# RMS norm factors of a hybrid decoder trunk moved behind the turn and the projections

### What is the reference?

```python
def rmsnorm(x, g):
    y = x * rsqrt(mean(x * x, axis=-1, keepdims=True) + 1e-6)
    return y * g

for l in range(2):
    h = rmsnorm(x, g_mix[l])
    proj = h @ w_in[l]          # A q/k/v | B q/k/v | C c_q, c_kv, k_rope | 3 gates of 1024
    ...                         # three attentions y_a, y_b, y_c; C norms c_q and c_kv again
    g = sigmoid(gates)
    mix = g0 * (y_a @ w_a) + g1 * (y_b @ w_b) + g2 * (y_c @ w_c)
    x = x + mix @ w_out[l]
    h2 = rmsnorm(x, g_ffn[l])
    # peer: scores from h2 @ w_peer_q, top 16 of 8 heads = 128 picks per token,
    # each pick a row of 1024 gathered from peer_u (dot with h2) and one from peer_v (added)
    x = x + peer_ffn(h2, w_peer_q[l], sub_keys[l], peer_u[l], peer_v[l])
return rmsnorm(x, g_final)
```

### Which lines change?

For both norms of each stage, TensorE turns `xs` itself and not the normed row. The norm's weights lie with the model dimension on partitions (`gains`, made once by a load of 32 rows of 128 and one turn) and are multiplied in while the turned blocks leave PSUM: by VectorE (`turned_x`), and in the first turn of stage 1 by ScalarE in eight copies with a scale. 1 / rms (`rms`) is a scale per token in ScalarE's evacuation of each product. `hrow` as a normed row is gone; the normed row of the second norm is still made, by VectorE straight into `acc` (`normalised`), where ScalarE copied it before. The broadcast loads of `g_mix` are gone.

```diff
+        gainrow = sb("gainrow", [DEPTH * 2 * KC, P])
+        gains = sb("gains", [P, DEPTH, 2, KC])
+        rms = sb("rms", [P, 2])
...
 SyncE, start
-            sp.dma_start(gmix[:, :], bcast(g_mix[0])).then_inc(gmix_in, 16)
+            for l in range(DEPTH):
+                for j, vec in enumerate((g_mix, g_ffn)):
+                    at = (2 * l + j) * KC
+                    sp.dma_start(gainrow[at:at + KC, :], vec[l].rearrange("(c p) -> c p", p=P)).then_inc(gains_in, 16)
...
 SyncE, stage 2
-                    sp.dma_start(gmix[:, :], bcast(g_mix[1])).then_inc(gmix_in, 16)
...
 ScalarE, first part
-                for i in range(2):
-                    evac(s, HT0 + i, hT[:, 4 * i:4 * i + 4, :])
-                evac(s, PC, crow)
+                if s == 1:
+                    for i in range(2):
+                        ...
+                        for c in range(4):
+                            last = copy(hT[:, 4 * i + c, :], proj[b][:, c * P:(c + 1) * P], gains[:, 0, 0, 4 * i + c:4 * i + c + 1])
+                        last.then_inc(proj_free[b], 1)
+                norm = rms[:, 0:1]
+                act.wait_ge(rms_ready.sem, rms_ready.at(s, 0))
+                evac(s, PC, crow, scale=norm)
                 ...                              # and so for each projection of x
 ScalarE, second part
                 root(s, 3, 1)
-                for i in range(2):
-                    evac(s, H2T0 + i, hT[:, 4 * i:4 * i + 4, :])
                 if s == 0:
                     root(1, 0, 1)
+                act.wait_ge(rms_ready.sem, rms_ready.at(s, 1))
                 for i in range(2):
-                    evac(s, PQR0 + 2 * i, rowtmp[:, i, :])
+                    evac(s, PQR0 + 2 * i, rowtmp[:, i, :], scale=rms[:, 1:2])
                 ...
-                    act.wait_ge(pe_sum_used, 2 * s)
-                act.wait_ge(h2_ready.sem, h2_ready.at(s))
-                copy(acc[:, :], h2row[:, :]).then_inc(h2_copied.sem, 1)
...
 VectorE, first_norm
+                if s == 0:
+                    ...                          # gains out of PSUM
+                    turned_x(s, HT0, 0)
                 mean_square(stat[:, 0:1], xs[:, t, :], hrow[:, :], D).then_inc(mean_ready.sem, 1)
+                if s > 1:
+                    turned_x(s, HT0, 0)
                 dve.wait_ge(root_ready.sem, root_ready.at(s, 0))
-                link(V.reciprocal(stat[:, 8:9], stat[:, 4:5]))
-                V.scalar_tensor_tensor(out=hrow[:, :], in0=xs[:, t, :], scalar=stat[:, 8:9], in1=gmix[:, :],
-                                       op0=ALU.mult, op1=ALU.mult).then_inc(h_ready.sem, 1)
+                V.reciprocal(rms[:, 0:1], stat[:, 4:5]).then_inc(rms_ready.sem, 1)
+
+            def turned_x(s, use, j):
+                ...
+                for i in range(2):
+                    b = bank_of(s, use + i)
+                    dve.wait_ge(proj_ready.sem, proj_ready.at(s, use + i))
+                    V.tensor_tensor(hT[:, 4 * i:4 * i + 4, :], proj[b][:, :].rearrange("p (c t) -> p c t", c=4),
+                                    gains[:, l, j, 4 * i:4 * i + 4].unsqueeze(2).to_broadcast([P, 4, P]), ALU.mult)\
+                        .then_inc(proj_free[b], 1)
...
 VectorE, second part, after the two adds of w_out's product to xs
+                turned_x(s, H2T0, 1)
                 mean_square(stat[:, 0:1], xs[:, t, :], hrow[:, :], D).then_inc(mean_ready.sem, 1)
                 adds.part(ADDS[3])
                 dve.wait_ge(root_ready.sem, root_ready.at(s, 3))
-                link(V.reciprocal(stat[:, 8:9], stat[:, 4:5]))
-                V.scalar_tensor_tensor(out=h2row[:, :], in0=xs[:, t, :], scalar=stat[:, 8:9], in1=gffn[:, :],
-                                       op0=ALU.mult, op1=ALU.mult).then_inc(h2_ready.sem, 1)
+                V.reciprocal(rms[:, 1:2], stat[:, 4:5]).then_inc(rms_ready.sem, 1)
                 if s == 0:
+                    normalised(s)
                     first_norm(1)
                 adds.part(ADDS[4])
                 ...                              # routing
                 if s > 0:
                     adds.rest()
                     adds.sums()
+                    normalised(s)
+
+            def normalised(s):
+                ...
+                V.scalar_tensor_tensor(out=acc[:, :], in0=xs[:, t, :], scalar=rms[:, 1:2], in1=gffn[:, :],
+                                       op0=ALU.mult, op1=ALU.mult).then_inc(h2_copied.sem, 1)
...
 TensorE
-                pe.wait_ge(h_ready.sem, h_ready.at(s))
+                if s < TILES:
+                    pe.wait_ge(x_in, 16 * (s + 1))
+                else:
+                    pe.wait_ge(pe_sum_used, 2 * (s - TILES + 1))
                 ...
-                    transposes(s, HT0 + i, [hrow[:, c * P:(c + 1) * P] for c in range(4 * i, 4 * i + 4)])
+                    transposes(s, HT0 + i, [xs[:, t, c * P:(c + 1) * P] for c in range(4 * i, 4 * i + 4)])
                 ...
-                pe.wait_ge(h2_ready.sem, h2_ready.at(s))
-                for i in range(2):
-                    transposes(s, H2T0 + i, [h2row[:, c * P:(c + 1) * P] for c in range(4 * i, 4 * i + 4)])
+                for i in range(2):
+                    evacuated(s, WO0 + i)
+                    transposes(s, H2T0 + i, [xs[:, s % TILES, c * P:(c + 1) * P] for c in range(4 * i, 4 * i + 4)])
```

More of the change, by code:

```diff
@@ L178, in trunk @@
         xs = sb("xs", [P, TILES, D])
-        gmix = sb("gmix", [P, D])
+        gainrow = sb("gainrow", [DEPTH * 2 * KC, P])
+        gains = sb("gains", [P, DEPTH, 2, KC])
         gffn = sb("gffn", [P, D])
@@ L190, in trunk @@
         hT = sb("hT", [P, KC, P])
-        h2row = sb("h2row", [P, D])
+        rms = sb("rms", [P, 2])
         stat = sb("stat", [P, 16])
@@ L287, in trunk @@
         ffn_params = sem("ffn_params")
-        gmix_in = sem("gmix_in")
+        gains_in, gains_ps, gains_sb = (sem(n) for n in ("gains_in", "gains_ps", "gains_sb"))
+        gfinal_in = sem("gfinal_in")
         w_in_sem = [sem(f"w_in{i}") for i in range(W_SLOTS + len(W_KEPT) + W_EXTRA)]
@@ L296, in trunk @@
         proj_free = [sem("proj_free0"), sem("proj_free1")]
-        h_ready = mark("h_ready", 1)
+        rms_ready = mark("rms_ready", 2)
         mean_ready = mark("mean_ready", 4)
@@ L313, in trunk @@
         mix_ready = mark("mix_ready", 2)
-        h2_ready = mark("h2_ready", 1)
         h2_copied = mark("h2_copied", 1)
@@ L371, in dve_rows, with final_dst @@
             return 2 * PICKS * s - pe_rows(s) + phase * PICKS
+        def final_dst(t):
+            return hrow[:, :] if t == 0 else mixers[:, 0:D]
         block = ctx.enter_context(nc.Block())
@@ L468, in _ @@
                         sp.wait_ge(route_ready.sem, route_ready.at(s - 1, 1))
-                        sp.wait_ge(h2_ready.sem, h2_ready.at(s - 1))
+                        sp.wait_ge(h2_copied.sem, h2_copied.at(s - 1))
                         load_ffn_params(1)
                     load_weights(s, name)
-            sp.wait_ge(h_ready.sem, h_ready.at(STAGES - 1))
-            sp.dma_start(gmix[:, :], bcast(g_final)).then_inc(gmix_in, 16)
+            sp.wait_ge(h2_copied.sem, h2_copied.at(STAGES - 1))
+            sp.dma_start(gffn[:, :], bcast(g_final)).then_inc(gfinal_in, 16)
             for t in range(TILES):
                 sp.wait_ge(fin_row, t + 1)
-                sp.dma_start(out[t], (hrow if t == 0 else h2row)[:, :]).then_inc(out_written, 16)
+                sp.dma_start(out[t], final_dst(t)).then_inc(out_written, 16)
             sp.wait_ge(out_written, 16 * TILES)
@@ L540, in dense_first @@
                     root(s, 0, 1)
-                for i in range(2):
-                    evac(s, HT0 + i, hT[:, 4 * i:4 * i + 4, :])
-                evac(s, PC, crow)
+                if s == 1:
+                    for i in range(2):
+                        b = bank_of(s, HT0 + i)
+                        act.wait_ge(proj_ready.sem, proj_ready.at(s, HT0 + i))
+                        for c in range(4):
[4 more added lines that the diff above has]
+                evac(s, PC, crow, scale=norm)
                 if s == 0:
                     tables()
-                evac(s, AQR, rowtmp[:, 0, 0:A_HEADS * HD])
-                evac(s, AKR, rowtmp[:, 1, 0:A_HEADS * HD])
+                evac(s, AQR, rowtmp[:, 0, 0:A_HEADS * HD], scale=norm)
+                evac(s, AKR, rowtmp[:, 1, 0:A_HEADS * HD], scale=norm)
                 evac(s, AQT, qTA[:, :, :], scale=HD ** -0.5)
-                evac(s, AV, vA[:, t, :])
+                evac(s, AV, vA[:, t, :], scale=norm)
                 if s == 0:
@@ L556, in dense_first @@
                     root(s, 1, 2)
-                evac(s, BQR, rowtmp[:, 0, :])
-                evac(s, BKR, rowtmp[:, 1, :])
+                evac(s, BQR, rowtmp[:, 0, :], scale=norm)
+                evac(s, BKR, rowtmp[:, 1, :], scale=norm)
                 evac(s, BQT, qTB[:, :, :], scale=HD ** -0.5)
-                evac(s, BV, vB[:, t, :])
```

(52 more changed lines are left out.)

### What does the profiler show before the change?

The page is one execution under the profiler, slowest core; times in us unless marked ns, Lnnn a source line. Parts: engine busy times, 40 slices in busy tenths (PEclk is TensorE's granted clock), DMA queues, the critical chain, the costliest instruction groups (busy, mean ns, idle before and its releaser), DMA issues.

```text
span 1864.1 us, 11094 instructions
## 1 busy us (share of the span) xinstructions
PE 1122.4 (60%) x2766; PEld 502.3 (27%) x2766; DVE 1456.6 (78%) x2792; ACT 247.7 (13%) x553; POOL 981.1 (53%) x1028
## 2 busy tenths in 40 slices
PE   7988744655577676762667756765558740004655
PEld 4443422332232232331332222333324210001111
DVE  1133998998879983689878997399888999998777
ACT  2231111111011001111102100111202110001010
POOL 0000436555556762456555765155655767777774
PEclk9989977887799978886789987978679985556687
DMA  9946799999999999999999999999999999999997
GB/s 332 330 176 206 281 382 403 404 404 407 401 400 408 376 387 402 337 404 407 404 402 406 387 363 400 366 403 403 407 401 373 409 373 399 410 409 409 410 409 316
DMA packets 235890, 704.10 MB, mean 378 GB/s; under 512 B 19681, under 2 KB 38929, under 8 KB 235827
## 3 DMA queue, kind: packets, MB, share of 16 engines
q0 software_dynamic: 147456, 536.94, 73.3%
q1 hardware_dynamic: 88371, 166.46, 24.7%
HBM read 702.00 MB, written 1.32 MB: 377 GB/s over the span
## 4 chain that ended last, share of the span: by engine, by line
DMA 37%; DVE 35%; PE 16%; POOL 5%; issue 5%; ACT 1%; DVEq 0%; SPq 0%; POOLq 0%
DMA rows<-peer_u,index 15%; PE proj L1157 12%; DVE acc L716 10%; DVE rows L706 10%; DMA rows<-peer_v,index 10%; DMA weights<-w_in 8%; POOL rows L499 5%; DMA weights<-w_out 4%; PE proj L1147 2%; DVE gates L1057 1%; DVE gates L1058 1%; DVE gates L1055 1%; PE proj L1139 1%; DVE bestpos L1026 1%; DVE gates L1029 1%
## 5 line engine op out<-in xcount | busy, mean ns | idle before, releaser
L499 POOL DMA_INDIRECT rows<-peer_u,index x512 | 485.9, 949 | 567.9 <-DVE rows L706 284.4
L706 DVE SCALAR_TENSOR_TENSOR rows<-rows,acc 128x1024 f32<-128x1024 f32 x512 | 606.3, 1217 | 56.5 <-DMA rows<-peer_u,index 50.9
L499 POOL DMA_INDIRECT rows<-peer_v,index x512 | 495.0, 967 | 294.2 <-DVE acc L716 150.9
L1157 PE MATMUL proj<-weights,hT 128*128 128x512 f32 (+2 forms) x960 | 501.4, 680 | 92.1 <-DMA weights<-w_in 73.7
L716 DVE SCALAR_TENSOR_TENSOR acc<-rows,coef,acc 128x1024 f32<-128x1024 f32 x352 | 452.8, 1286 | 95.5 <-DMA rows<-peer_v,index 70.9
L1344 PE MATMUL psT<-rows,attention 128*128 128x512 f32 x304 | 187.7, 702 | 312.8 <-ACT attention L519 172.5
L1157 PEld LDWEIGHTS proj<-weights,hT 128*128 128x128 f32 x960 | 210.9, 228 | 352.5 <-issue 224.8
L1344 PE MATMUL psO<-rows,attention 128*128 128x512 f32 x304 | 173.1, 654 | 0.0
L1344 PEld LDWEIGHTS psT<-rows,attention 128*128 128x128 f32 x304 | 49.9, 202 | 445.2 <-DMA rows<-peer_v,index 264.8
L519 ACT ACTIVATE attention<-ident,coef 128x128 f32<-128x128 f32 x152 | 58.0, 399 | 315.1 <-PE psO L1344 310.7
L1278 PE MATMUL psT<-ident,attention 128*128 128x128 f32 x96 | 23.1, 347 | 125.7 <-DVE recip L923 52.1
(11 more groups left out here) (171 smaller groups left out, 857.7 us busy)
## 6 DMA issues: line engine op xcount, KB each, us to landing
weights<-w_in SPq DMA_DIRECT2D x62, 1024.0 KB, 15.7
weights<-w_out SPq DMA_DIRECT2D x16, 1024.0 KB, 20.1
weights<-w_pq SPq DMA_DIRECT2D x16, 1024.0 KB, 21.2
weights<-w_in SPq DMA_DIRECT2D x20, 768.0 KB, 14.3
rows<-w_in SPq DMA_DIRECT2D x10, 1024.0 KB, 14.9
rows<-peer_u,index POOLq DMA_INDIRECT x512, 13.8
rows<-peer_v,index POOLq DMA_INDIRECT x512, 11.7
weights<-w_c SPq DMA_DIRECT2D x8, 768.0 KB, 13.0
```

The lines of the kernel that those rows point to most:

```text
L499: pool.indirect_dma_start(rows[:, slot, :], None, (peer_u, peer_v)[phase], bass.IndirectOffsetOnAxis(ap=index[:, s % 2, k:k + 1], axis=0))\
L706: V.scalar_tensor_tensor(out=rows[:, slot, :], in0=rows[:, slot, :], scalar=1.0, in1=acc[:, :], op0=ALU.mult, op1=ALU.mult, accum_out=acts ...
L1157: last = nc.tensor.matmul(bank[:, 0:width], hT[:, k, :], w[:, c, :], start=(k == 0), stop=(k == KC - 1))
```

### What were the times without the change?

| | before |
|---|---|
| median of 3 runs | 1865.53 us (1865.22 to 1867.32) |
| the profiled execution's own time | 1866.02 us |
| its span, first to last instruction | 1864.1 us |
| mean granted TensorE clock | 0.812 |
| VectorE busy | 1456.6 us (78%) |
| TensorE busy | 1122.4 us (60%) |
| GpSimd busy | 981.1 us (53%) |
| ScalarE busy | 247.7 us (13%) |
| DMA | 704.10 MB, 378 GB/s on average |
| of it the row gathers | 536.94 MB |
| the chain that ended last | DMA 37%, VectorE 35%, TensorE 16%, GpSimd 5%, issue 5%, ScalarE 1% |

### Did it help?

The edit saved 0.67% of the run time.

| | before | after |
|---|---|---|
| median | 1866.42 us (1865.22 to 1869.95, 4 runs) | 1854.31 us (1853.20 to 1856.41, 4 runs) |
| ratio | | 0.9933, 95% interval 0.9916 to 0.9951 |
| the profiled execution's own time | 1866.02 us | 1856.41 us |
| its span | 1864.1 us | 1854.6 us |
| VectorE busy | 1456.6 us | 1460.2 us |

The kernel became 0.67% faster. On a median of 1866.42 us that is 12.5 us, with the interval 9.1 to 15.7 us; about 6 us had been forecast. No engine became less busy, apart from small changes: the gain is in waits. The profiled execution of after was the slowest of its four, so the two traces differ by 9.5 us only.

The account below looks back on a forecast made before the run. Bounds: stage 0's dense chain, then DMA at 405 GB/s with VectorE nearly as busy, VectorE itself in routing. Terms 6.6 - 1 + 1.3, about 6.5 us, cut a little: 1859.5 us, range 1854 to 1866.

Parts of the forecast that it names:

- the gain lies mostly in stage 0 and carries to the end: Stage 0, start and second norm: together 6.6 us less, shifting everything behind; faster stages 1 to 3 mostly meet unlanded weights or rows.
- the second norm in stage 0: Stage 0, last add to xs to query projection: 5.15 us shrink to an estimated 2 us, 3.2 us less.
- Stages 1 to 3 and the handovers: Stages 1 to 3: VectorE's changes cost 1 us in all; one broadcast less in stage 2 returns 1.3 us.
- VectorE's new work: Stages 1 to 3: turned_x, idling and the write of acc, less saved waits, cost 0.3 us per stage, 1 us in all.
- a broadcast of 0.5 MB: Stage 2: one broadcast load less gives 1.3 us back at 405 GB/s.
- The head start: Stage 0, start: without the wait for g_mix the first projection begins near 9.5 us, not 12.91, 3.4 us less.
- The rival: Stages 1 to 3: added VectorE work and idling cost 10 us against 6.6, about 1869 us; no separate chance given.

### Why the time fell twice as far as forecast

**The main cause is stage 0, where nothing hides a wait.** The first gather cannot start before stage 0's routing, and from there the gathers and weights keep the DMA at 405 GB/s. Moving the norms off TensorE's path brought the first index from 200.43 to 193.31 us, 7.1 of the 9.5 us between the two traces, and the end follows it. Two other kernels with the same stage 0 reached it at 190.35 and 192.25 us, 10.1 and 8.2 us ahead of before. The gain there has two parts. With only the second norm's turn in stage 0 held back behind the normed row again, the ratio rises from 0.9933 to 0.9960, 5.0 of the 12.5 us. With only the old start put back (broadcast load, turn behind 1 / rms) it rises to 0.9952, 3.5 us, of which about a third is a delay that the kernel before did not have: its first projection came 6.9 us later than in the changed kernel, and 4.8 us later before the change, so an estimated 2.4 us (3.5 x 4.8 / 6.9) are the change's own.

**The prediction that the gain lies mostly in stage 0 and carries to the end held.** It foresaw what bounds each part: the dense chain first, then the DMA's stream with VectorE close behind. The two parts of stage 0 give an estimated 7.4 of the 12.5 us by the ratios (5.0 + 2.4). With everything put back the kernel took 1.0013 of the time before; as it then had some 6.2 us of waits that the kernel before did not have, and was only 2.4 us slower, this does not show that no other gain is hidden.

**The step that failed: the second norm in stage 0 was forecast at 3.2 us less.** The prediction took the length of the wait off the path (5.15 us to about 2) and left the matmuls behind it as long as they were. From the last add to xs to the first index the trace shows 35.09 us before and 28.80 us after, 6.3 us less. The wait's 4.04 us of idle TensorE had also lowered the granted clock, to 0.51 on average over 5 us, and the 16 matmuls of the query projection took 9.98 us at it; with an idle time of 0.83 us the clock stayed at 1.00 and they took 7.10 us. A kernel with the old wait took 9.98 us and 35.47 us for the stretch; the same kernel with 25 useless turns in the wait took 7.11 us and 32.62 us, and 1855.36 us in place of 1859.77. So 2.85 us of the gain is clock. The row that showed it was in the prediction's own hands: 9.98 us for 16 matmuls of 512 columns; in the same trace 32 of them took 13.97 us in the w_out product just ahead. The Trainium skill, page "TensorE: Matmul & The Clock Gate", section "HAM oscillation — how this bites in real kernels", describes this pattern for long waits on a DMA: each time the next burst of matmuls starts throttled, and takes longer for it. The trace agrees, here behind a wait for VectorE, with 9.98 against 7.10 us.

This step accounts for 3.1 us of the 6.5 us that the forecast fell short (1.8 us by the ratios). The cause of the rest stays open.

**Stages 1 to 3 and the handovers were forecast at 0.3 us gained, and what they gained is not shown.** (A handover is the stretch from the last add of one retrieval's sums to the first dot product of the next.) The prediction charged 1 us for VectorE's new work and credited 1.3 us for a broadcast of 0.5 MB. A kernel with that load, the first norm's old order in stages 2 and 3 and ScalarE's old order at the handovers took 3.2 us more by the ratios (the intervals, 0.9916 to 0.9951 and 0.9936 to 0.9963, overlap). But in it VectorE waits for TensorE's turn at the first norms, so that its three handovers take 16.3 us together, against 11.7 us in the changed kernel and 12.3 us before; its 3.2 us cannot be read as a gain of the change. The traces before and after show this much: into stage 3's own retrieval, ScalarE's 1.03 us copy stood ahead of its 1.28 us table load and the 0.31 us exponent, and VectorE waited 2.78 us for them. With the write of acc on VectorE they are done before, and that handover takes 2.80 us in place of 4.35 us, 1.55 us less. The prediction named this and gave it no price of its own. The handovers at the first norms of stages 2 and 3 take 4.57 and 4.33 us in place of 4.11 and 3.79 us, 1.0 us more. The Trainium skill, page "ScalarE: Activation LUTs", section "What ACT_TABLE_LOAD costs", gives about 1283 ns for a table load whatever the set; the trace agrees with 1.28 us. It adds about 1380 ns of drain for each switch; this trace shows none, as the copy ends at 1530.66 us, the load starts at 1530.68 us and the exponent at 1531.97 us.

**The head start was forecast at 3.4 us and was of that order.** The first projection began at 8.12 us, not at the 9.5 us estimated, 4.8 us earlier than before. In five traces with the early start 0.8 to 3.8 us of it were left at the w_out product of stage 0. The part that was lost differs from one execution to the next.

**The rival was priced too high.** It was that VectorE's added 1.4 us and its idling in each of stages 1 to 3 would come to 10 us. In stage 3 the routing starts 25.9 us after the last add to xs, where it was 24.7 us before (1414.48 - 1389.74): 1.2 us, not 3.4. In stage 2 it is 1.2 us more too, and in stage 1 0.1 us less. In return the query projection of stage 3 starts 9.2 us sooner behind that add (2.3 us in place of 11.5 us), and no gain from it is seen: with the turns of stages 1 to 3 held back again the kernel took 1855.27 us, against 1854.31 us, and the ratios differ by 0.0001.

What stays open: where the other 3 to 5 us of the shortfall come from, what the load and the first norms of stages 2 and 3 gained, and why single executions lose between 1 and 4 us of a head start. From the first index to the end of the span the kernel before took 1663.67 us and the changed one 1661.31 us; but four kernels that differ only ahead of that index (the changed one, the one with the second norm's turn in stage 0 held back, that one with 25 useless turns in the wait, and the one with the old start) took 1656.32 to 1663.44 us for it. So one trace of each cannot place a gain of 2 us there. The shares of 5.0 and 2.4 us come from ratios whose intervals are 0.0015 to 0.0018 wide to either side, 3 us, and are less sure than the stretches read within stage 0 of one trace.

### What carries over to other kernels?

Before pricing a wait on TensorE, compare the time of one matmul behind it with the same matmul elsewhere: here 16 took 9.98 us behind a wait of 4.04 us and 7.10 us behind one of 0.83 us, so that holding the turn back by 3.8 us cost another 2.85 us behind it. A factor per token commutes with a product over the other axis, so a norm can leave the path into TensorE whenever the evacuation has room for a scale; that pays where nothing runs under the norm (stage 0: 5.0 us), and nothing that could be seen where weights and rows set the pace (stages 1 to 3: 1855.27 us without it, 1854.31 us with it). After moving a copy from one engine to another, look at what stood behind it in that engine's list: here an exponent with its table load, 1.55 us of a handover. Look also at what the copy now holds up in its new place: two other handovers became 0.5 us longer each. And when a part is put back to price it, compare the stretches of that run with those of the kernel before: here the old order of the first norms, put back with the evacuation left on VectorE, gave handovers of 6.6 and 6.4 us that were 4.1 and 3.8 us before, and so priced something that had never been there.

### What did the runs show of the hardware that was not expected?

- Useless work can make a kernel faster. In the kernel with the second norm's turn of stage 0 held back, 25 turns of the identity in TensorE's wait (2.89 us) brought the next 16 matmuls from 9.98 to 7.11 us, the granted clock staying at 1.00, and the whole kernel from 1859.77 to 1855.36 us. That is no faster than the changed kernel, which has no such wait (1854.31 us).
- A scale per partition is not free in ScalarE's evacuation. The same evacuation of 128 x 512 took 0.60 us without one in the kernel before, and 0.69 us with `rms` as its scale in the changed kernel (shortest/median/longest in ns, first and last start; before, then after):

```profile
L519 ACT ACTIVATE vB<-proj x4: 597/597/598, 60.6 to 1188.5; 128x512 f32<-128x512 f32 x4
L527 ACT ACTIVATE vB<-proj,rms x4: 687/687/689, 57.1 to 1175.4; 128x512 f32<-128x512 f32 x4
```

- Executions spread early. The same instructions up to stage 0's w_out product reached it between 147.46 and 150.43 us in the traces of five kernels that are the same up to there.
